# A two-layer hybrid encoder: four reordered queues, and the merge's first product begun in the delta stage

## The chip, the cores and the metric

The kernel runs on one core of a Trainium2 chip. The metric is the device time of one execution in microseconds (us).

## What is computed

One sequence of 1024 tokens, width 1024, goes through two layers. In each layer, cut to what matters here:

```
h = rmsnorm(x)
parts = h @ w_in                          # 1024 x 8464
o_a = windowed attention; o_b = differential attention
qkv = silu(conv5(c_qkv)); q, k = l2norm
o_c = rmsnorm(delta_rule forward + backward)   # 4 heads of 128
y_a = (o_a * silu(a_z)) @ w_bo_a          # 512 x 1024; y_b, y_c alike
merged = gate_a * y_a + gate_b * y_b + gate_c * y_c
x = x + merged @ w_out
```

All is float32. The delta rule is a scan over the sequence with a 128x128 state a head, made here in chunks of 128 tokens.

## The kernel before

Everything is kept with its channels on the 128 partitions and the 1024 tokens along the free axis. A product in full precision is three products of rounded parts: each operand is split into a high part (an fp32r copy) and a low part (operand minus high part). A unit is 128 output columns; its weights, 128x8x128, go by DMA to `w_stage[s]`, are split into `w_hi[s]` and `w_lo[s]` (s is the unit's parity), and a *half* of a unit is 24 matmuls of 512 columns: 8 row blocks times three products (`Side.part`, line 270). ScalarE evicts a half by `Side.out` (line 285).

A layer has six stages: projection (`project`), window attention, full attention, preparation (`prepare`), delta stage (`delta_rule`), merge (`merge_output`). Each is a `Phase`: the five engines each run their own list of instructions, ordered by semaphores, and at the stage's end all meet at a barrier (line 205). The order on each engine is written out by hand. A wait blocks all that stands behind it on that engine or queue. DMAs are issued by SyncE (`sp`) and some by ScalarE. `AHEAD` presets a stage's semaphores for work that the stage before has done.

The 66 units of `w_in` don't fit into the projection: 10 are made there, the others are *side* work that fills TensorE's waits in the other stages. The last 24 are halves of `prepare` (16 units, `half(n)`) and of `delta_rule` (8 units, halves 0 to 15). Half 0 of a stage is made by the stage before (`lead`, line 301).

**Projection.** POOL splits units 2 to 4 in a loop, multiplies three tiles by the sines (line 598), splits units 5. Here a unit index stands for a pair (s = 0, 1). DVE multiplies by the cosines and adds (lines 777, 780), ScalarE makes the high parts (line 700), DVE the low ones (line 783), for the window stage. ScalarE's evictions are `outs(i)` (line 674).

**Preparation.** Four heads. For each, DVE makes three convolutions of five taps (`taps`), ScalarE tanh, squares, roots, exponentials and evictions, in the order of the loop at line 1868; `out_half(h, n)` evicts a half and, for odd n, makes the high weights of a later unit (`high`, line 1860), for which `weights(k)` of SyncE must have landed. POOL makes the low weights (line 1742). TensorE's `total` (line 1779) wants the squares (line 1833). SyncE's queue has the puts of the products, `put_products` (six DMAs), between the loads.

**Delta stage.** DVE first inverts 32x32 blocks; the result goes to DRAM (`solved`) and comes back as block loads (lines 2012, 2015). Then a chunk's inverse is made in four block stages `blocks(c, stage)`, each followed by moves on ScalarE, and 8 steps c follow. A step on TensorE: state products (line 2174), `blocks(c+1, 0)`, v_new (line 2185), `blocks(c+1, 1)`, state updates (line 2193), in the steps of `LATE` one side half, `blocks(c+1, 2)`, outputs (lines 2204, 2206), `blocks(c+1, 3)`. Halves 1 to `EARLY - 1` come before chunk 0's blocks, three between its stages, the rest in the steps of `LATE`. SyncE loads in iteration c what step c+2 needs: 14 block loads, 4 half inputs, 4 step inputs, the last behind the stores of step c. `first` (4 x 512 KB, the gated window attention's output) overlays the second half of `h_lo`, so it is loaded after the last side half; its parts `first_hi` (ScalarE, line 2269) and `first_lo` (DVE, line 2351) and the split of the first two weight tiles of w_bo_a (POOL, lines 2110, 2112) are made in step 7.

**Merge.** For i in 0 to 11 and s in 0, 1, `product(i, s)` (line 219) is 24 matmuls of a branch with 512 rows; DVE weights it with its gate (line 2550), POOL splits the weights of i+1 behind it (lines 2453, 2455). SyncE loads gates, then weights 1 (line 2393).

## Time and profile before

| | us |
|---|---|
| median of 3 runs | 2785.14 (2784.3 to 2786.0) |
| the profiled execution | 2786.62 |
| its span, first to last instruction | 2784.8 |
| TensorE busy | 2668.5 (96%) |
| DVE, ScalarE, POOL busy | 1500.0, 1154.5, 1157.1 |
| mean granted TensorE clock | 0.988 |

PE is TensorE, PEld its weight loads, DVE VectorE, ACT ScalarE, POOL GpSimd, SP SyncE; a q behind a name is the engine's sequencer. In a timeline a row is: start in us, length in us, engine, line, operation, output<-inputs, count, and in brackets how long the engine stood idle before it and what ended that. A clock of 1.0 is 2.4 GHz, 0.5 is 1.2 GHz.

### The profile page before, as it was taken

To read this page: it belongs to the slowest core of one execution; us is meant where nothing else is said; L and a number is where in the kernel's file an instruction comes from. 1 tells how busy PE (TensorE), PEld (TensorE's weight loads), DVE (VectorE), ACT (ScalarE), POOL (GpSimd) and SP (SyncE) were. 2 spreads that over 40 slices of the span, in tenths; PEclk is the share of its full clock that TensorE was granted. 3 is DMA by queue.
4 is the path that set the end of the run, shared out by engine and by line. 5 is a ranking of instruction groups with operands and counts; after the bars stand their busy time and mean duration, and the time that the engine had idled before them with its cause. 6 is when DMAs were issued, how large, how long until landed. Compare 5 with 4: busy or idle time off the path is not lost. (4 is left out here: it accounts for less than half of the span.)

```text
span 2784.8 us, 39093 instructions
## 1 busy us (share of the span) xinstructions
PE 2668.5 (96%) x15158; PEld 2132.5 (77%) x15158; DVE 1500.0 (54%) x1835; ACT 1154.5 (41%) x1914; POOL 1157.1 (42%) x1074
## 2 busy tenths in 40 slices
PE   8999999999999989999999999999999999899998
PEld 4877777777778879778767777777777778797786
DVE  5256437776467343476244554377754854235742
ACT  3134426666365414342121444366654553244211
POOL 2555345342365440253435543634324555203533
PEclk9999999999999999999999999999999999999999
DMA  6433323222356546754244433323214655567432
GB/s 206 147 111 99 121 86 114 88 94 69 122 178 188 183 148 160 241 183 129 83 155 132 126 106 107 108 92 99 84 61 137 216 181 163 151 166 265 154 114 106
DMA packets 394072, 380.89 MB, mean 137 GB/s; under 512 B 90144, under 2 KB 332448, under 8 KB 393888
## 3 DMA queue, kind: packets, MB, share of 16 engines
q1 hardware_dynamic: 356256, 300.58, 35.9%
q10 hardware_dynamic: 37632, 77.80, 7.3%
q8 instruction: 121, 1.98, 0.3%
q14 instruction: 63, 0.52, 0.1%
HBM read 248.22 MB, written 130.09 MB: 136 GB/s over the span
## 5 line engine op out<-in xcount | busy, mean ns | idle before, releaser
L270 PE MATMUL pair<-h_hi,w_hi 128*128 128x512 f32 x1728 | 707.3, 409 | 31.4 <-ACT ev L285 21.6
L270 PE MATMUL pair<-h_hi,w_lo 128*128 128x512 f32 x1728 | 676.9, 392 | 0.0
L270 PE MATMUL pair<-h_lo,w_hi 128*128 128x512 f32 x1728 | 676.2, 391 | 0.0
L249 POOL TENSOR_TENSOR w_hi<-w_stage,masks 128x256 fp32r<-128x256 f32 x304 | 237.3, 811 | 626.3 <-PE pair L270 549.0
L270 PEld LDWEIGHTS pair<-h_hi,w_hi 128*128 128x128 f32 x1728 | 326.3, 189 | 144.8 <-issue 61.6
L270 PEld LDWEIGHTS pair<-h_hi,w_lo 128*128 128x128 f32 x1728 | 325.8, 189 | 71.6
L270 PEld LDWEIGHTS pair<-h_lo,w_hi 128*128 128x128 f32 x1728 | 326.4, 189 | 67.3 <-issue 6.1
L285 ACT ACTIVATE ev<-pair 128x512 f32<-128x512 f32 x224 | 132.8, 593 | 418.6 <-PE pair L270 370.9
L254 POOL TENSOR_TENSOR w_lo<-w_stage,w_hi 128x256 fp32r<-128x256 f32 x304 | 228.6, 783 | 6.0
L1742 POOL TENSOR_TENSOR w_lo<-w_stage,w_hi 128x256 fp32r<-128x256 f32 x128 | 150.0, 1202 | 164.3 <-ACT w_hi L1860 164.3
L1498 ACT ACTIVATE diff_p<-pair,diff_stat 128x1024 f32<-128x1024 f32 x128 | 142.9, 1117 | 124.9 <-DVE diff_stat L1600 124.7
L219 PE MATMUL pair<-h_hi,w_hi 128*128 128x512 f32 x512 | 158.5, 391 | 0.0
L219 PE MATMUL pair<-h_lo,w_hi 128*128 128x512 f32 x512 | 157.8, 389 | 0.0
L219 PE MATMUL pair<-h_hi,w_lo 128*128 128x512 f32 x512 | 157.6, 389 | 0.0
L1600 DVE TENSOR_REDUCE diff_stat<-pair 128x1 f32<-128x1024 f32 x128 | 150.3, 1216 | 1.3 <-PE pair L1367 0.6
L2455 POOL TENSOR_TENSOR w_lo<-w_stage,w_hi 128x512 fp32r<-128x512 f32 (+1 forms) x60 | 125.7, 2096 | 57.5 <-ACT w_hi L2512 54.1
L2453 POOL TENSOR_TENSOR w_hi<-w_stage,masks 128x512 fp32r<-128x512 f32 (+1 forms) x44 | 75.4, 1713 | 171.3 <-PE pair L219 151.8
L1154 DVE SCALAR_TENSOR_TENSOR win_s<-pair,band 128x768 f32<-128x768 f32 (+1 forms) x64 | 57.0, 891 | 122.7 <-PE pair L1000 122.5
L1626 DVE SCALAR_TENSOR_TENSOR diff_p<-diff_p,diff_stat,diff_p 128x1024 f32<-128x1024 f32 x64 | 98.0, 1531 | 46.0 <-ACT diff_p L1507 45.8
L1089 ACT ACTIVATE win_s<-win_s,small 128x385 f32<-128x385 f32 (+1 forms) x128 | 74.7, 586 | 107.0 <-DVE small L1159 107.0
L1562 DVE TENSOR_TENSOR diff_a_lo<-pair,diff_a_hi 128x1024 fp32r<-128x1024 f32 x64 | 78.2, 1222 | 71.2 <-ACT diff_a_hi L1520 60.7
L219 PEld LDWEIGHTS pair<-h_hi,w_hi 128*128 128x128 f32 x512 | 95.5, 188 | 21.3 <-issue 1.7
(311 smaller groups left out, 5016.1 us busy)
## 6 DMA issues: line engine op xcount, KB each, us to landing
w_stage<-in_w_in SPq DMA_DIRECT2D x132, 512.0 KB, 4.6
proj<-ev ACTq DMA_DIRECT2D x132, 512.0 KB, 2.8
gate<-proj SPq DMA_DIRECT2D x48, 512.0 KB, 3.5
prep_x<-proj SPq DMA_DIRECT2D x24, 512.0 KB, 4.0
resid<-xT SPq DMA_DIRECT2D x16, 512.0 KB, 5.9
diff_vx<-proj SPq DMA_DIRECT2D x16, 512.0 KB, 3.5
prep_g<-gc_rows SPq DMA_DIRECT2D x16, 512.0 KB, 5.1
qd_t<-prep_eg SPq DMA_DIRECT2D x16, 512.0 KB, 2.8
```

The costliest lines, as they stand in the source:

```text
L219: last = nc.tensor.matmul(pair[0:m, half, :], lhs[:, k, 0:m], rhs[:, k, half * HALF:(half + 1) * HALF], start=(k == 0 and n == 0), stop=(k ...
L249: last = nc.gpsimd.tensor_tensor(w_hi[s][:, part], w_stage[s][:, part], bcast(ones, PIECE), ALU.mult)
L254: last = nc.gpsimd.tensor_tensor(w_lo[s][:, part], w_stage[s][:, part], w_hi[s][:, part].bitcast(F32), ALU.subtract)
L270: last = nc.tensor.matmul(bank(self.bank_of(2 * k + half)), a[s][:, c, :], b[:, c, w], start=(c == 0 and n == 0), stop=(c == KC - 1 and n ...
L285: nc.scalar.activation(ev[s][:, half * HALF:(half + 1) * HALF], bank(self.bank_of(2 * k + half)), ACT.Tanh if gate else ACT.Copy, scale=0. ...
L1498: nc.scalar.activation(p[c][:], flat(pairs[c]), ACT.Exp, bias=st[:, 0, c:c + 1], accum_out=st[:, 2, c:c + 1]).then_inc(q["exped"], 1)
L1562: nc.vector.tensor_tensor(a_lo[:, :, w], by_tile(pairs[2]), a_hi[:, :, w].bitcast(F32), ALU.subtract)\
L1600: nc.vector.tensor_reduce(st[:, 0, c:c + 1], flat(pairs[c]), AX_X, ALU.max, negate=True)\
L1626: nc.vector.scalar_tensor_tensor(out=p[0][:], in0=p[1][:], scalar=st[:, 4, 0:1], in1=p[0][:], op0=ALU.mult, op1=ALU.add).then_inc(q["mixed ...
L1742: last = nc.gpsimd.tensor_tensor(w_lo[s][:, part], w_stage[s][:, part], w_hi[s][:, part].bitcast(F32), ALU.subtract)
L2453: nc.gpsimd.tensor_tensor(hi, stage, bcast(ones, kc), ALU.mult).then_inc(q[f"w_hi{s}"], 1)
L2455: nc.gpsimd.tensor_tensor(lo, stage, hi.bitcast(F32), ALU.subtract).then_inc(q[f"w_lo{s}"], 1)
```

## The change

- In the projection POOL multiplies by the sines between the two splits of pair 4, and ScalarE makes the high parts of the window's tiles before `outs(4)`.
- In the preparation SyncE issues `weights(4h+1)` ahead of the first `put_products`; ScalarE's evictions of halves 1, 2 and 3 of the first head each move forward by one or two operations.
- In the delta stage `EARLY` becomes 11 and `LATE` (2, 4), so that one more half comes before chunk 0's blocks and every later one moves forward a place. `first` and the two weight tiles are loaded at the end of SyncE's iteration 4; ScalarE makes `first_hi` at the ends of steps 5 and 6, POOL makes `first_lo`.
- TensorE makes the merge's product (0, 0): its first quarter in step 7 before the outputs, the other three after them. The merge leaves it out and finds its semaphore preset.

```diff
--- before
+++ after
@@ -158,8 +158,8 @@
 "o_out0", "o_out1", "o_put00", "o_put01", "o_put10", "o_put11"] + SIDE + ["next_in0", "next_in1",
-"next_hi", "branch_in", "branch_hi"])
-AHEAD["merge"] = {"w_lo0": 1, "w_lo1": 1, "o_hi": 4, "o_lo": 4}
+"next_hi", "next_lo", "branch_in", "branch_hi", "branch_lo"])
+AHEAD["merge"] = {"w_lo0": 1, "w_lo1": 1, "o_hi": 4, "o_lo": 4, "sum0": 1}
 SIGNALS["merge"] = ["in10", "in11", "in12", "in13", "o_hi", "o_lo",
@@ -589,13 +589,15 @@
         set_signals("win")
-        with pool.Fori(2, pairs_of_units) as i:
+        with pool.Fori(2, pairs_of_units - 1) as i:
             for s in range(2):
                 split(i, s)
+        split(pairs_of_units - 1, 0)
         pool.wait_ge(q["tables_in"], START + 48)
             nc.gpsimd.tensor_tensor(win_xr[r][:], win_xr[r][:], sin[:], ALU.mult).then_inc(q["win_sin"], 1)
+        split(pairs_of_units - 1, 1)
         for s in range(2):
@@ -693,11 +695,11 @@
         nc.scalar.activation(decay[:, 5], t2, ACT.Exp).then_inc(q["pre_act"], 1)
-        with act.Fori(4, pairs_of_units) as i:
-            outs(i)
         for r in range(3):
             nc.scalar.activation(win_hi[r][:], win_x[r][:], ACT.Copy).then_inc(q["win_hi"], 1)
+        with act.Fori(4, pairs_of_units) as i:
+            outs(i)
         for s in range(2):
@@ -1709,8 +1711,8 @@
             if h:
+                weights(4 * h + 1)
                 put_products(h - 1, 0)
-                weights(4 * h + 1)
                 load_decay(h, 0)
@@ -1868,13 +1870,13 @@
                 out_half(0, 0)
+                out_half(0, 1)
                 tanh(1, 0)
-                out_half(0, 1)
+                out_half(0, 2)
                 tanh(0, 0)
-                out_half(0, 2)
                 square(1, 0)
+                out_half(0, 3)
                 square(0, 0)
-                out_half(0, 3)
                 to_exp(0, 0)
@@ -2003,7 +2005,7 @@
     LB, GC, NEG, EL, ET = 1, 2, 3, 4, 5
-    EARLY, LATE, FIRST_WEIGHTS = 10, (1, 3, 5), 6
+    EARLY, LATE, FIRST_WEIGHTS = 11, (2, 4), 6

@@ -2084,13 +2086,14 @@
                     step_inputs(c + 2, d)
-        sp.wait_ge(q["side_sum"], START + 2 * (N_GATE - PREPARED))
-        for k in range(4):
-            sp.dma_start(first[:, k, :], gated[k]).then_inc(q["branch_in"], 16)
-        w_l = w_bo_a.rearrange("l (k p) e -> l p k e", p=P)[ds(l, 1)].rearrange("o p k e -> (o p) k e")
-        for s in range(2):
-            sp.wait_ge(q["side_lo"], START + N_GATE - PREPARED - 1 + s)
-            sp.dma_start(w_stage[s][:, 0:4, :], w_l[:, :, s * P:(s + 1) * P]).then_inc(q[f"next_in{s}"], 16)
+            if c == LATE[-1]:
+                sp.wait_ge(q["side_sum"], START + 2 * (N_GATE - PREPARED))
+                for k in range(4):
+                    sp.dma_start(first[:, k, :], gated[k]).then_inc(q["branch_in"], 16)
+                w_l = w_bo_a.rearrange("l (k p) e -> l p k e", p=P)[ds(l, 1)].rearrange("o p k e -> (o p) k e")
+                for s in range(2):
+                    sp.wait_ge(q["side_lo"], START + N_GATE - PREPARED - 1 + s)
+                    sp.dma_start(w_stage[s][:, 0:4, :], w_l[:, :, s * P:(s + 1) * P]).then_inc(q[f"next_in{s}"], 16)

@@ -2109,7 +2112,11 @@
             pool.wait_ge(q["next_hi"], START + s + 1)
-            nc.gpsimd.tensor_tensor(lo, stage, hi.bitcast(F32), ALU.subtract)
+            nc.gpsimd.tensor_tensor(lo, stage, hi.bitcast(F32), ALU.subtract).then_inc(q["next_lo"], 1)
+        for k in range(4):
+            pool.wait_ge(q["branch_hi"], START + k + 1)
+            nc.gpsimd.tensor_tensor(first_lo[:, k, :], first[:, k, :], first_hi[:, k, :].bitcast(F32), ALU.subtract)\
+                .then_inc(q["branch_lo"], 1)

@@ -2157,6 +2164,12 @@

+        def branch_part(k):
+            for n, (lhs, rhs) in enumerate(((w_hi, first_hi), (w_hi, first_lo), (w_lo, first_hi))):
+                for half in range(2):
+                    nc.tensor.matmul(pairs[0][:, half, :], lhs[0][:, k, :], rhs[:, k, half * HALF:(half + 1) * HALF],
+                                     start=(k == 0 and n == 0), stop=(k == 3 and n == 2))
+
         for n in range(1, EARLY):
@@ -2196,6 +2209,12 @@
                 blocks(c + 1, 2)
+            if not more:
+                pe.wait_ge(q["branch_lo"], START + 4)
+                pe.wait_ge(q["next_lo"], START + 1)
+                for d in range(2):
+                    pe.wait_ge(q[f"vd{d}"], START + c)
+                branch_part(0)
             for d in range(2):
@@ -2208,6 +2227,8 @@
                 blocks(c + 1, 3)
+        for k in range(1, 4):
+            branch_part(k)

@@ -2263,10 +2284,6 @@
                 moves(c + 1, 0)
-            else:
-                act.wait_ge(q["branch_in"], START + 64)
-                for k in range(4):
-                    nc.scalar.activation(first_hi[:, k, :], first[:, k, :], ACT.Copy).then_inc(q["branch_hi"], 1)
             for d in range(2):
@@ -2287,6 +2304,11 @@
                 moves(c + 1, 3)
+            if c in (NT - 3, NT - 2):
+                if c == NT - 3:
+                    act.wait_ge(q["branch_in"], START + 64)
+                for k in range(2 * (c - NT + 3), 2 * (c - NT + 3) + 2):
+                    nc.scalar.activation(first_hi[:, k, :], first[:, k, :], ACT.Copy).then_inc(q["branch_hi"], 1)
         for d in range(2):
@@ -2346,9 +2368,6 @@
                     last.then_inc(q[f"s{d}"], 1)
-        for k in range(4):
-            dve.wait_ge(q["branch_hi"], START + k + 1)
-            nc.vector.tensor_tensor(first_lo[:, k, :], first[:, k, :], first_hi[:, k, :].bitcast(F32), ALU.subtract)

@@ -2464,6 +2483,8 @@
             for s in range(2):
+                if (i, s) == (0, 0):
+                    continue
                 pe.wait_ge(q[f"w_lo{s}"], START + i + 1)
```

## Rows read from the trace of the kernel before

**Rows 1.** Waits of TensorE, whole span: line waited for, total us, times, longest

```profile
PE pair L2135 <- DMA delta_u<-solved: 11.5, 2, 6.1
PE pair L1779 <- ACT prep_t L1833: 9.4, 2, 4.7
PE pair L270 <- POOL w_lo L1742: 6.0, 4, 1.6
PE pair L270 <- PEq L205: 2.6, 6, 0.7
```

**Rows 2.** Windows: span; busy of PE, PEld, DVE, ACT, POOL; clock; DMA

```profile
156.00:160.00 4.00, 3.08 (x12) 2.88 (x13) 0.60 (x1) 1.70 (x4) 0.00 (x0) 0.57 0.31 73
1157.00:1164.00 7.00, 6.29 (x16) 5.01 (x17) 0.15 (x1) 0.00 (x0) 0.00 (x0) 0.55 0.74 239
```

**Rows 3.** Timeline at the end of layer 0's projection

```profile
117.42 2.40 POOL L575 TENSOR_TENSOR w_lo<-w_stage,w_hi 128x1024 fp32r<-128x1024 f32 x1
...
150.37 6.23 DVE L783 TENSOR_TENSOR ahead_lo<-ahead_x,ahead_hi 128x1024 fp32r<-128x1024 f32 x3 [1.56 <-ACT ahead_hi L700]
...
151.15 3.23 POOL L575 TENSOR_TENSOR w_lo<-w_stage,w_hi 128x1024 fp32r<-128x1024 f32 x1
...
156.92 1.30 PE L983 MATMUL pair<-masks,ahead_vx 128*128 128x128 f32 x5 [3.83 <-PEq L205]
```

**Rows 4.** Timeline of layer 0's preparation, first and second head

```profile
751.73 1.06 ACT L1829 ACTIVATE prep_t<-k_all 128x1024 f32<-128x1024 f32 x1 [9.22 <-DVE k_all L1941]
...
753.32 0.50 PE L270 MATMUL pair<-h_hi,w_hi 128*128 128x512 f32 x1 [1.59 <-ACT ev L285]
...
800.43 0.43 SPq L239 DMA_DIRECT2D w_stage<-in_w_in  x1
...
805.00 1.06 ACT L1860 ACTIVATE w_hi<-w_stage 128x1024 fp32r<-128x1024 f32 x1 [9.40 <-DMA w_stage<-in_w_in]
...
808.91 3.78 PE L1779 MATMUL pair<-prep_t,masks 128*128 128x512 f32 x4 [4.74 <-ACT prep_t L1833]
```

**Rows 5.** Timeline at the start of layer 0's delta stage

```profile
1019.75 0.89 PE L2135 MATMUL pair<-delta_t,delta_qm 64*32 64x32 f32 x32 [6.11 <-DMA delta_u<-solved]
...
1020.16 0.47 SPq L239 DMA_DIRECT2D w_stage<-in_w_in  x1
...
1028.42 2.83 POOL L254 TENSOR_TENSOR w_lo<-w_stage,w_hi 128x256 fp32r<-128x256 f32 x4
```

**Rows 6.** Timeline of the delta steps 5 and 6, TensorE and SyncE's queue

```profile
1112.89 2.05 PE L2174 MATMUL pair<-delta_st,k_all 128*128 128x128 f32 x16
...
1122.58 1.85 SPq L2015 DMA_DIRECT2D delta_u<-solved  x4
...
1131.03 2.05 PE L2174 MATMUL pair<-delta_st,k_all 128*128 128x128 f32 x16
...
1134.14 3.24 SPq L2089 DMA_DIRECT2D first<-gated  x4
```

**Rows 7.** Line 2015, steps' loads of delta_u, 1105 to 1130: landing

```profile
DMA to landing us min/median/max: 1.8/2.2/3.3
```

**Rows 8.** Line 2093, loads of w_bo_a behind those of first: landing

```profile
DMA to landing us min/median/max: 8.3/8.9/9.3
```

**Rows 9.** Timeline of step 7 and of the merge's start, layer 0

```profile
1145.47 3.90 ACT L2269 ACTIVATE first_hi<-first 128x1024 fp32r<-128x1024 f32 x4 [0.68 <-DMA first<-gated]
...
1150.14 0.35 PE L2204 MATMUL pair<-delta_qd,delta_st 128*128 128x128 f32 x1 [1.88 <-ACT delta_vw L2274]
...
1157.71 0.76 PE L219 MATMUL pair<-first_hi,w_hi 128*128 128x512 f32 x1 [3.76 <-PEq L205]
...
1158.86 1.68 SPq L2393 DMA_DIRECT2D w_stage<-in_w_bo_a  x2
...
1166.13 1.30 POOL L2453 TENSOR_TENSOR w_hi<-w_stage,masks 128x512 fp32r<-128x512 f32 x1 [13.79 <-PE pair L219]
...
1171.46 1.22 DVE L2550 SCALAR_TENSOR_TENSOR merged<-gate,pair 128x1024 f32<-128x1024 f32 x1 [4.16 <-PE pair L219]
```

## The prediction

> **What bounds the kernel.** The table of the profile says that TensorE is busy 96% of the span, so it idles 116 us, and the list of its waits [rows 1] shows this idle time as short waits at named places, each once or twice a layer. So time can only come from two things: a wait that goes, and the clock. The windows around the seams [rows 2] show a granted clock of 0.57 and 0.55 where it is 1.0 elsewhere: behind a wait of 3.8 us TensorE works for some us at 1.2 instead of 2.4 GHz. So I cost each part as its wait plus the work then done at half speed: charged behind a wait of 3.7 or more, not below 2.5, and in between unknown. The change adds no arithmetic: every product is still made once.
>
> **Projection's end.** The seam to the window stage stands 3.83 us on DVE's low parts, which end at 156.6 (150.37 + 6.23), and on POOL's last split, ending 154.4 [rows 3]. Both are slow because they run together: POOL's 128x1024 subtract takes 2.40 us alone and 3.23 beside DVE's. In the change POOL multiplies by the sines after pair 4's first split, at 119.8 (117.42 + 2.40), some 11 us earlier; DVE starts its chain at 128.6 as before (it waits for ScalarE's decay) and no longer for POOL, ScalarE makes the high parts before its last four evictions, and DVE's low parts are done by about 147 to 150. ScalarE's wait for the third rotation (until 143 to 144) delays the eviction of unit 8, wanted by nobody before the next one at 147.7. Pair 4's second split moves behind the sines and is ready at 132 to 134; TensorE wants it at 136.7. What ends last is then TensorE itself at 153.1, POOL at 152.7 (147.8 + 2 x 2.4). A seam that TensorE reaches last costs 0.4 (2.6 over 6 [rows 1]). Wait: 3.8 - 0.3 = 3.5. Clock: 2.8 us at half speed, 1.4. **Gain 4.9 a layer, 9.8**; bounds 2.0 (POOL still 3.2 a pass, clock still lost) and 5.2.
>
> The Trainium skill (SBUF — State Buffer, section "Who interferes with whom") says that a DVE instruction with two SBUF inputs and a GpSimd instruction that reads SBUF exclude each other for a whole instruction; the trace's 3.23 against 2.40 agrees. It also says that a DVE instruction with one SBUF input doesn't contend; by that the new POOL subtractions of the delta stage, beside DVE operations that read PSUM, stay at 2.40. By the dearer row alone they would cost 3.23, 1.7 more a layer, and the sum below would be 13.
>
> **Preparation, first head.** Today ScalarE stands 9.2 us before tanh(1,0) with the eviction of half 1 queued behind, and TensorE waits 1.59 for it; then 1.65 for the low weights made late by it, and 1.4 again at 793 [rows 1, 4]. With the eviction first half 3 starts 1.6 sooner, and the high weights, which wait for a DMA until about 750, are ready before half 4 wants the low ones: 3.2 gained, 3.4 with the hand-over. ScalarE's own chain (square, eviction 3, high weights, square) only moves by 1.2, but the second total moves by 3.5 because TensorE comes to it earlier; normalisation, products and turns follow, and half 8 waits 1.7 for low weights instead of 1.4. **The second head** starts with the longest wait, 4.74: ScalarE idles 9.40 for weights 5, issued at 800.43 behind a put of six DMAs, and square(1,1) comes behind that. Issued ahead of the puts they leave at 791.3 on the moved time scale, land 5 later, and the squares come at 800.9 and 804.3. Then the total waits 0.3; half 10 waits 2.1 for the eviction of half 8, which now follows the second square. It starts at 804.9 instead of 811.7: 6.8. And the four matmuls of the total ran at half clock, 3.78 [rows 4], and half 10 behind them in part: 1.9 more, which I take in one layer only, since the total alone gains nothing that the 6.8 doesn't hold. **Gain 8.7 + 6.8 = 15.5.** The puts leave 0.5 later and POOL and DVE are not waited for there. Bounds: 8 (both new waits longer, the clock lost as now) and 17.
>
> **Delta stage, start.** TensorE waits 6.11 (5.4 in layer 1) for the first level blocks, whose loads are issued when the solved blocks have landed [rows 1, 5]. Half 10 now lies in that wait: 5.5 us for 24 products. ScalarE issues its part of the loads behind the eviction of half 9, which ends before the solved blocks have landed, so they land as now; 0.6 is left. But every later half moves forward one place and the loads do not: half 12 needs weights 6, whose DMA is issued at 1020.16 and whose low part is ready at 1031.25 (1028.42 + 2.83). TensorE is there at 1026.6 (1019.75 + 0.6 + 5.5 + 0.6). **A new wait of 4.6**, with some 1.7 of clock. The third block stage and half 13 then end 3.2 later than half 12 does now, with one more half done: 5.5 - 3.2 - 1.7 = 0.6 in layer 0; in layer 1, where the first wait is 5.4 and would vanish, I take 2.0. **Gain 2.6**, bounds 0 and 7.
>
> **Steps.** A step with a half takes 18.14 [rows 6], so 12.6 without. Steps 0 and 1 now both lack one, while SyncE needs about 12 for a step's 22 loads (0.46 each by [rows 6] would be 10, the fourteen below take 8): 1.1 lost once, bounds 0 and 3. **The price of the early loads** is larger. SyncE issues `first` (4 DMAs, 3.24 us) and w_bo_a (2, about 1.8) at the end of iteration 4, ahead of step 7's loads. Let T be the start of step 4. SyncE is through its step inputs at T+21.2 (1134.14 - 1112.89, the same shape of step), through the new six at T+26.3, through step 7's fourteen at T+34.3 (0.46 each by the row of line 2015 and 0.81 by that of `first`: 6.5 to 11.3; I take 8, near the first), landed 2.2 later [rows 7]: T+36.5. TensorE wants them at T + 18.1 + 12.6 + 2.05 = T+32.8. **A new wait of 3.7 a layer**, and 1.7 for the clock: -5.4 a layer, -10.8; bounds 0 (only if SyncE caught up) and -14.4 a layer.
>
> **Last step and seam.** ScalarE's 3.90 of high parts leave the way of vw, which removes the 1.88. But TensorE now waits for all four low parts: high 2 and 3 at 1144.8 to 1146.8, POOL's last two at 2.40 each, 1150.6; TensorE is there at 1148.3. So 2.3 of wait, 1.35 of branch products (6 at 0.224: 24 lie between 1166.1 and 1171.5 [rows 9]), 3.8 of outputs, 4.05 of branch products, 0.4 of seam: the merge starts at 1160.2 instead of 1157.7. It then has only product (0,1), 5.4; weights 1 are issued 1.3 after the start, land 5 later and POOL needs 2 x 1.3, so (1,0) starts 9.1 after the start, **behind a new wait of 3.7**, at 1169.3 instead of 1171.4. Gain 2.1, less 1.9 for a clock that the new wait costs: 0.2 a layer, **0.4**, bounds -8 and +4 together.
>
> **Sum:** 9.8 + 15.5 + 2.6 - 1.1 - 10.8 + 0.4 = 16.4. The profiled execution took 2786.6 (span 2784.8) and would take 2770.2; the median of the runs is 1.5 below it, so 2785.1 - 16.4 = **2768.7**.
>
> **Rivals.** *The new waits keep the clock* (three a layer, 1.7 to 1.9 each): up to 11 less, 2758. For it: they are shorter than the 4.7 of [rows 4]. Against: 3.8 cost it [rows 2]. Chance 0.14. *ScalarE takes the preparation's gain back*: its order in the first head is a chain, and only 1.2 of it moves by itself; then 8 instead of 15.5, 2776. Chance 0.15. *The delta stage pays more*: step 7's small loads land like w_bo_a's behind `first`, 8.9 after issue [rows 8] instead of 2.2: the wait is 10.4 and the clock 3.4, -13.8 a layer where I have -5.4, 2785.5, no change. Chance 0.05. *Slower*: the same backlog held for 13 us, as 2.5 MB stand ahead of the fourteen: wait 14.5 and clock 3.4, -17.9 a layer, 2793.7. It decides from a landing of 8.7 us, where the 27.2 gained elsewhere is spent, and is slower by 0.2% from 11.5. Against it: loads issued 5 to 8 us after `first` find most of it landed. Chance 0.04. The Trainium skill (DMA: Bandwidth & Descriptors, section "Two DMAs through the same engine are not ordered") says that descriptors of one queue start in order, which speaks for this queueing. The 8.9 behind `first` against 2.2 alone [rows 7, 8] agrees in kind. *The change does nothing*, since everything moved was hidden: waits of 9.4 and 3.8 stand bare in [rows 3, 4]; 0.02, at 2785.
>
> **Chances.** Mine 0.60. Something under 0.2% (5.6 us) can't be told from no change. Faster by more needs a sum above 5.6: mine, the clock kept and the third case: 0.87 with the ends of their bounds taken off. Within: 0.08, slower 0.05. The range 8 times in 10: 2756 (the clock kept, and the seam at its bound) to 2783 (the preparation's gain halved and the delta stage 6 worse).
>
> **What would show it.** Right: the seam before line 983 falls from 3.8 to under 1 with the clock at 1.0; ScalarE's 9.4 for weights 5 gone, the wait at line 1779 under 1; the wait for delta_u under 1 and a new one for w_lo (line 254) of about 4; a new wait before line 2135 in step 6 of 3 to 4; a new one of 2 to 3 before the branch products; the seam under 0.5; and 3.7 for w_lo at the merge's product (1,0). Wrong: any of the three new waits absent, or one above 6; or further halved clock in the preparation.

## The result, and the profile after

The changed kernel takes **2781.03 us** (median of 20 runs, 2776.7 to 2787.7), the one before 2787.36 (20 runs of the same chips, 2781.3 to 2792.7): ratio **0.9979 [0.9972, 0.9985]**, 5.9 us less by the ratio. Foretold were 16.4 less and 2768.7; the time lies in the range of 2756 to 2783, the gain is a third of the one forecast. The profiled execution took 2783.17, span 2781.3. First its waits of TensorE, as in [rows 1]: line waited for, total us, times, longest.

```profile
PE pair L2142 <- issue: 12.9, 4, 6.2
...
PE pair L219 <- POOL w_lo L2474: 8.3, 3, 3.8
...
PE pair L2170 <- POOL first_lo L2118: 4.8, 2, 2.4
PE pair L1781 <- ACT prep_t L415: 4.5, 2, 2.5
PE pair L270 <- POOL w_lo L254: 4.4, 2, 2.7
PE pair L2142 <- DMA delta_u<-solved: 4.1, 2, 2.5
PE pair L1781 <- ACT prep_t L1835: 4.0, 2, 2.0
...
PE pair L985 <- PEq L205: 0.6, 2, 0.3
```

(L985, L1781, L1835, L2142, L2187, L2198 and L2017 are the lines 983, 1779, 1833, 2135, 2174, 2185 and 2015 of before.) Against [rows 1]: the wait for delta_u fell from 11.5 to 4.1, the one for the squares from 9.4 to 4.0, the seam of the projection is gone. New are 12.9 before the block stages ("issue": the profile names no releaser), 8.3 for the merge's low weights, 4.8 for the low parts of `first`, 4.4 for w_lo at line 254 and **4.5 for a root at L415**. The prediction has neither this last one nor the 1.3 of the 8.3 that comes later in layer 0's merge; the others it has. The timeline shows the places in layer 0:

```profile
152.32 1.07 PE L985 MATMUL pair<-masks,ahead_vx 128*128 128x128 f32 x8 [0.30 <-PEq L205]
...
796.70 3.64 PE L1781 MATMUL pair<-prep_t,masks 128*128 128x512 f32 x4 [1.94 <-ACT prep_t L1835]
799.53 1.07 PE L270 MATMUL pair<-h_hi,w_hi 128*128 128x512 f32 x1
...
807.83 1.95 PE L1781 MATMUL pair<-prep_t,masks 128*128 128x512 f32 x4 [1.99 <-ACT prep_t L415]
...
816.57 0.47 PE L270 MATMUL pair<-h_hi,w_hi 128*128 128x512 f32 x1 [1.31 <-ACT ev L285]
...
1129.43 0.88 PE L2142 MATMUL pair<-delta_t,delta_qm 64*32 64x32 f32 x32 [6.23 <-issue]
...
1149.42 0.73 PE L2170 MATMUL pair<-first_hi,w_hi 128*128 128x512 f32 x2 [2.40 <-POOL first_lo L2118]
...
1159.18 0.70 PE L219 MATMUL pair<-first_hi,w_hi 128*128 128x512 f32 x2 [0.45 <-PEq L205]
...
1168.09 0.73 PE L219 MATMUL pair<-first_hi,w_hi 128*128 128x512 f32 x2 [3.18 <-POOL w_lo L2474]
```

The seam that stood 3.83 in [rows 3] stands 0.30; the total of [rows 4] waits 1.94 instead of 4.74, but its four matmuls still take 3.64, against 1.95 for the next total: half clock. The largest new wait is at 1129.43, and a window over it (columns as in [rows 2]) shows a clock of 0.74 over 13 us, of which 6.2 are the wait:

```profile
1124.00:1137.00 13.00, 7.57 (x113) 7.15 (x114) 2.78 (x8) 4.97 (x14) 9.63 (x6) 0.74 0.55 141
```

**Waits and clock apart.** Each run comes with its span and its mean granted clock. Span x (1 - clock) is what the lower clock cost, if TensorE is the bound throughout; I call the difference the rest, the waits and the work at full speed. It also counts a low clock under which TensorE only stands, so it puts the clock's cost high and the rest low. The rest of one kernel scatters by 1.5 to 3.6 from run to run, so that a mean of 5 runs is good to about 1. Means over the runs of each kernel (the clock is given to 0.001, which is 2.8 us in one run):

| kernel | runs | span | clock | by the clock | rest |
|---|---|---|---|---|---|
| before, beside the first four below | 16 | 2785.1 | 0.9872 | 35.7 | 2749.4 |
| changed | 20 | 2779.3 | 0.9896 | 28.9 | 2750.4 |

So by this measure the changed kernel stands still for as long as the one before (+1.0, within the scatter); what it gained is the clock. The two profiles say the same: TensorE is busy 2666.0 of 2781.3 us, before 2668.5 of 2784.8, so it stands 115.3 against 116.3.

### The profile page after: what moved, and what is told of

It is laid out like the page before. It is cut to its first block and busy times, and to the rows that moved or that the text cites. A ratio compares the mean times of both kernels' runs of the same rounds, so it can differ in the third digit from the quotient of the medians.

```text
span 2781.3 us, 39093 instructions
## 1 busy us (share of the span) xinstructions
PE 2666.0 (96%) x15158; PEld 2130.8 (77%) x15158; DVE 1476.5 (53%) x1827; ACT 1154.6 (42%) x1914; POOL 1157.3 (42%) x1082
## 3 DMA queue, kind: packets, MB, share of 16 engines
q1 hardware_dynamic: 356256, 300.58, 35.7%
## 5 line engine op out<-in xcount | busy, mean ns | idle before, releaser
L254 POOL TENSOR_TENSOR w_lo<-w_stage,w_hi 128x256 fp32r<-128x256 f32 x304 | 228.1, 782 | 6.0
L1744 POOL TENSOR_TENSOR w_lo<-w_stage,w_hi 128x256 fp32r<-128x256 f32 x128 | 144.3, 1157 | 158.9 <-ACT w_hi L1862 158.9
L219 PEld LDWEIGHTS pair<-h_hi,w_hi 128*128 128x128 f32 x512 | 95.5, 188 | 21.3 <-issue 1.7
```

Source lines behind the costliest of these rows:

```text
L219: last = nc.tensor.matmul(pair[0:m, half, :], lhs[:, k, 0:m], rhs[:, k, half * HALF:(half + 1) * HALF], start=(k == 0 and n == 0), stop=(k ...
L254: last = nc.gpsimd.tensor_tensor(w_lo[s][:, part], w_stage[s][:, part], w_hi[s][:, part].bitcast(F32), ALU.subtract)
L1744: last = nc.gpsimd.tensor_tensor(w_lo[s][:, part], w_stage[s][:, part], w_hi[s][:, part].bitcast(F32), ALU.subtract)
```

## The experiments

Ratios are to the kernel before, timed on the same chip beside each; "against the changed kernel" is the difference of the ratios times 2787. The table gives all of them, with 4 to 12 runs each; the texts follow.

| kernel | median us | ratio [95%] | by the clock | rest |
|---|---|---|---|---|
| e1_projection | 2771.45 | 0.9946 [0.9933, 0.996] | 27.1 | 2743.1 |
| e2_preparation | 2778.42 | 0.9964 [0.9951, 0.9978] | 32.2 | 2743.8 |
| e3_delta_merge | 2797.09 | 1.0033 [1.0021, 1.0045] | 36.8 | 2758.9 |
| e4_early_half | 2784.30 | 0.9991 [0.9982, 1.0001] | 33.4 | 2748.8 |
| lo_each | 2777.86 | 0.9966 [0.9953, 0.9979] | 29.4 | 2746.2 |
| first_later | 2766.26 | 0.9923 [0.991, 0.9936] | 22.7 | 2740.9 |
| weights6_ahead | 2772.25 | 0.9949 [0.9936, 0.9961] | 23.8 | 2747.0 |
| raw_last | 2779.72 | 0.9968 [0.9956, 0.998] | 28.2 | 2748.7 |
| w5_first | 2775.51 | 0.9963 [0.9951, 0.9976] | 30.5 | 2744.9 |
| act_order | 2776.52 | 0.9961 [0.9948, 0.9974] | 29.4 | 2745.0 |
| puts_last | 2784.69 | 0.9995 [0.9987, 1.0004] | 32.5 | 2751.0 |
| merge_w1 | 2784.43 | 0.9987 [0.9978, 0.9996] | 29.6 | 2752.0 |
| mended | 2752.89 | **0.9882 [0.9867, 0.9897]** | 22.0 | 2728.3 |
| no_merge_mended | 2753.27 | 0.9891 [0.9876, 0.9906] | 22.0 | 2729.5 |
| qm_twice | 2786.57 | 0.9999 [0.999, 1.0009] | 32.1 | 2751.9 |

### The parts alone

Four kernels take one part of the change each, on top of the kernel before.

**e1_projection**: the first two hunks of the change (POOL's sines, ScalarE's high parts).

> The kernel before with the projection's part alone (sines between the two splits, high parts before the last evictions). My theory, that the three parts add up and each is what its stretch of the two traces says: 10 us faster (ratio 0.9964), with the seam before line 983 (or its shifted number) at 0.3 and the clock at 1.0 there. Rival, that time won at one seam is given back at the next stage since POOL, DVE and the queues are not won with it: under 4 us faster.

The seam waits 0.5, the rest falls by 6.3 (7.0 foretold for the waits), the stages projection and window are 10.4 shorter in the two layers together. The whole, 15, is more than these stages hold. In the profiled executions the other 7.1 are spread over stages that the edit doesn't touch: 1.7 in the load of x, 1.7 in layer 0's preparation and 3.1 in layer 1's delta stage (about 2 of clock in each of these two), 1.2 at the end. So a stage differs by 1 to 3.5 us between two profiles though its code is the same, and what is said below of single stages is good to no more than that.

**e2_preparation**: the hunks of the preparation.

> The kernel before with the preparation's part alone (weights ahead of the puts, evictions ahead in the first head). My theory: 6 to 7 us faster (ratio 0.9976), 4 in layer 0 and 2.5 in layer 1, not the 15.5 forecast, because ScalarE in the second head waits for decay rows and weights 6, which the one queue delivers behind the puts. Rival, that the delta or projection parts disturbed it: 12 or more faster here.

Preparation 4.3 and 2.2 shorter, rest -5.6 (and layer 0's delta stage, which it doesn't touch, 3.4 longer): the miss of the prediction's largest term is here already, with nothing else changed.

**e3_delta_merge**: all hunks of the delta stage and the merge, the two others not.

> The change without its parts in projection and preparation: delta stage and merge alone. My theory: 11 to 13 us slower (ratio 1.0043), nearly all of it the wait of 6 us before step 7's block loads and the half clock behind it, in both layers. Rival, that this part gains by itself as it was meant to (a quarter of a product in an idle time, the rest over the seam): 2 or more faster.

This part alone is **slower by 0.33%**, 9.2 us; the rest rises by 9.5. It has the wait before step 7's blocks (6.0 of the 7.3 in layer 0), 3.1 at product (1,0), 2.4 for first_lo, 1.6 for w_lo.

**e4_early_half**: one line.

```diff
-    EARLY, LATE, FIRST_WEIGHTS = 10, (1, 3, 5), 6
+    EARLY, LATE, FIRST_WEIGHTS = 11, (2, 4), 6
```

> The kernel before with the move of the side halves alone (11 early, the late ones in steps 2 and 4), with no product of the merge made ahead. My theory: 3 to 5 us faster, 0 to 1 in layer 0 and 3 to 4 in layer 1, with a wait of 1.7 to 2.7 for the low weights of the seventh unit. Rival, that the steps without a half in 0 and 1 cost what the early half gains: within 1 us of the kernel before.

The half in the gap at the start gains 2.5 (3 to 5 foretold), which can't be told from no change. So in e3, at +9.2, what costs is the early `first` with what comes with the merge's product: some 12, the difference of the two runs.

The three parts alone make -15.0, -10.0 and +9.2, -15.8 in all, where the change makes -5.9. In the stages that each edits the profiled executions do add up (-10.4, -6.5, +13.3, sum -3.6, against -3.2 for the same stages of the changed kernel). Of the 10 by which the medians don't add up 4 are clock and 3 rest in the table; the interval of the sum is about +-6. What the surplus of the parts is stays open.

### The steps: which of the new waits cost what

SyncE's queue in the changed kernel, from the end of iteration 4 on (start, length of issue):

```profile
1111.72 2.03 SPq L2092 DMA_DIRECT2D first<-gated  x4
1113.80 2.15 SPq L2096 DMA_DIRECT2D w_stage<-in_w_bo_a  x2
1115.99 2.96 SPq L2031 DMA_DIRECT2D delta_qm<-qm_t  x1
1118.99 2.45 SPq L2014 DMA_DIRECT2D delta_t<-solved  x2
1121.49 2.78 SPq L2017 DMA_DIRECT2D delta_u<-solved  x4
1124.32 0.43 SPq L2031 DMA_DIRECT2D delta_qm<-qm_t  x1
```

Step 4 begins at T = 1090.36. SyncE reaches `first` at T+21.4 (foretold 21.2) and is through the six at T+25.6 (26.3). But the fourteen block loads then take 11.7 us (two are of 256 KB, twelve of 16 KB): the first one alone 2.96, where the same load of the other direction takes 0.43 in the last row. They are through at T+37.3 (34.3), and 1.8 later TensorE goes on; it was ready at 1123.2, T+32.8 as foretold. So the wait is 6.2, not 3.7. (In the runs below that leave this place as it is, it is 4.9 to 6.2 in layer 0 and 5.1 to 6.7 in layer 1.) In that stretch the 16 DMA engines are full (last two columns: DMA share, GB/s):

```profile
1116.00:1124.00 8.00, 7.20 (x77) 6.75 (x75) 2.62 (x11) 3.28 (x7) 0.00 (x0) 1.00 1.04 338
```

What holds TensorE up is the *issue*, behind 2.5 MB that are still being moved. The landings are late for the first three of the fourteen: 8.0 after issue for the one of 256 KB, 4.0 and 5.7 for the two behind it. Those that end last land soon once they are issued (L2017, 1100 to 1130, us min/median/max):

```profile
DMA to landing us min/median/max: 1.8/2.0/4.2
```

**lo_each**: each quarter of product (0,0) waits for its own low part.

```diff
-    pe.wait_ge(q["branch_lo"], START + 4)
+    pe.wait_ge(q["branch_lo"], START + 1)
...
     for k in range(1, 4):
+        pe.wait_ge(q["branch_lo"], START + k + 1)
         branch_part(k)
```

> The changed kernel with one edit: TensorE's four quarters of product (0,0) each wait for their own low part of `first` only, not the first quarter for all four. Theory: the wait of 2.40 us before the first quarter (POOL's fourth subtraction ends at 1149.4 in the trace of the changed kernel) is bare, and goes: POOL's first subtraction is made in step 6. The parts 1 to 3 find theirs ready at 1154. Part 0 then stands on the low weights next_lo or on nothing. 2.4 a layer and up to 0.6 of clock: 5 to 6 us less than the changed kernel, 11 less than the one before (2776). Rival: the wait moves to ScalarE's v parts or to the outputs behind the first quarter (high parts and vw of step 7 come later than the quarter), and less than 2 of the 5 are gained.

The wait of 2.40 is gone in both layers and nothing takes its place; rest -4.2. By the ratios 3.6 less than the changed kernel, where 5 to 6 were foretold; the two intervals meet, so by the time alone it is not certain.

**first_later**: lo_each, and the six large loads an iteration later, behind the fourteen.

```diff
-                step_inputs(c + 2, d)
-        if c == LATE[-1]:
+        if c == LATE[-1] + 1:
             sp.wait_ge(q["side_sum"], START + 2 * (N_GATE - PREPARED))
-            for k in range(4):
-                sp.dma_start(first[:, k, :], gated[k]).then_inc(q["branch_in"], 16)
...
                 sp.dma_start(w_stage[s][:, 0:4, :], w_l[:, :, s * P:(s + 1) * P]).then_inc(q[f"next_in{s}"], 16)
+            for k in range(4):
+                sp.dma_start(first[:, k, :], gated[k]).then_inc(q["branch_in"], 16)
+        for d in range(2):
+            if c + 2 < NT:
+                step_inputs(c + 2, d)
```

> The changed kernel with lo_each's edit, and the loads of `first` and of w_bo_a issued an iteration later, behind step 7's fourteen block loads and its half inputs (w_bo_a first); ScalarE's first_hi 0 and 1 in step 7 behind the moves of the third block stage, 2 and 3 behind the last moves. Theory (the six large loads hold up the issue of the fourteen small ones: 11.7 us for them in the changed kernel against some 8 elsewhere): the wait of 6.2 and 5.8 before the first block stage of step 7 goes, with its 6.8 us at half clock; of 9 a layer some 1 stays: 14 to 18 less than lo_each, 2760. Rival 1: the fourteen loads take 10 or more in any case, since SyncE is late by its 22 loads a step, and a wait of 3 or more stays. Rival 2: `first` now lands so late that the quarters wait 5 or more for first_lo and the gain is given back.

12.0 less than lo_each (0.9923 against 0.9966; 14 to 18 foretold). The fourteen loads take 7.6 us, 1110.88 to 1118.48, as the 8 of the prediction, and the wait before step 7's blocks is gone. What now stands behind the large loads is slow in its turn: two loads of 256 KB that take 0.38 and 0.36 a step earlier (L2048, `delta_at`) take 1.20 and 3.05. TensorE's waits from 1100 to 1180:

```profile
PE pair L219 <- POOL w_lo L2480: 3.4, 2, 3.1
PE pair L2198 <- ACT delta_u L2264: 3.2, 1, 3.2
...
```

The second is rival 2's price at another place. ScalarE, in order, stands 4.13 for `first`, with the eviction of step 6's outputs and the last move of step 7's blocks behind it:

```profile
1132.86 2.01 ACT L2272 ACTIVATE first_hi<-first 128x1024 fp32r<-128x1024 f32 x2 [4.13 <-DMA first<-gated]
...
1136.90 0.77 ACT L2264 ACTIVATE delta_u<-pair 64x256 f32<-64x256 f32 x2 [0.52 <-ACT delta_qd L2309]
```

And the clock: over the window 1124 to 1137, 0.74 in the changed kernel, it is now 1.00, though TensorE also stands 3.2 at its end. Two fifths of the gain (6.2 of 15.7 by the table, against the changed kernel) is clock.

**weights6_ahead**: FIRST_WEIGHTS 7 instead of 6.

> The changed kernel with the weights of unit 6 of the delta stage loaded ahead of the put of the solved blocks (seven instead of six at the stage's start). Theory: the new wait for w_lo behind chunk 0's block stages (1.7 and 2.7 us) stands on this load's late issue, and goes; 2 to 6 us less than the changed kernel, with the clock. Rival: w_stage comes free too late for it (the split of unit 4's weights) so that SyncE stands before the put of the solved blocks, these land later, and the wait for the first blocks (2.5 and 1.6 now) grows by what was saved or more: no change, or slower by up to 6.

The wait for w_lo is gone, the one for the first blocks did not grow (2.17 instead of 2.52): the load of 512 KB ahead of the put of the solved blocks holds nobody up. In all 8.4 less than the changed kernel, where 2 to 6 were foretold: rest -3.4, near the 1.7 and 2.7 of the wait in the two layers, and clock -5.1, more than this wait explains. TensorE's waits from 1005 to 1045, before with the changed kernel 2.5, **1.7 for w_lo**, 1.1:

```profile
PE pair L2142 <- DMA delta_u<-solved: 2.2, 1, 2.2
PE pair L2142 <- ACT delta_u L2263: 1.1, 1, 1.1
```

**merge_w1**: weights(1, s) first in the merge's queue, ahead of the gates.

> The changed kernel with the merge's weights(1,0) and (1,1) issued first in SyncE's list, ahead of g_raw and the gates (the two gates take 1 us of issue and 1 MB ahead of them). Theory: the wait of 3.2 and 3.9 for w_lo at product (1,0) stands on their landing; they are issued 1.3 and land up to 2 sooner, and it falls to 0 to 1.5; with the clock behind it 3 to 8 us less than the changed kernel. Rival: the gates land later by as much, DVE weights product (0,0) later, and the pair of banks it holds is wanted by (1,0) or the one after: the wait only changes its name.

The rival was right: 2.2 more than the changed kernel by the ratios, which is no certain difference, and not 3 to 8 less. The weights land sooner, the gates later, and TensorE waits in turn 2.1 for DVE's weighting and 2.1 for the low weights of the next unit (1155 to 1200):

```profile
PE pair L219 <- DVE merged L2571: 2.1, 1, 2.1
PE pair L219 <- POOL w_lo L2474: 2.1, 1, 2.1
```

### The preparation: what took the second head's gain

ScalarE in the changed kernel, second head of layer 0:

```profile
792.78 1.06 ACT L1862 ACTIVATE w_hi<-w_stage 128x1024 fp32r<-128x1024 f32 x1 [6.64 <-DMA w_stage<-in_w_in]
...
797.84 1.06 ACT L1835 ACTIVATE prep_t<-prep_yq 128x1024 f32<-128x1024 f32 x1 [1.20 <-DVE prep_yq L1949]
...
800.45 1.06 ACT L1846 ACTIVATE prep_eg<-prep_g 128x1024 f32<-128x1024 f32 x1 [1.07 <-DMA prep_g<-gc_rows]
...
804.20 1.06 ACT L1862 ACTIVATE w_hi<-w_stage 128x1024 fp32r<-128x1024 f32 x1 [2.20 <-DMA w_stage<-in_w_in]
805.28 1.28 ACT L411 ACT_TABLE_LOAD   x1
806.57 1.11 ACT L415 ACTIVATE prep_t<-pair,prep_eps 128x1024 f32<-128x1024 f32 x1
...
813.45 1.06 ACT L1846 ACTIVATE prep_eg<-prep_g 128x1024 f32<-128x1024 f32 x1 [1.42 <-DMA prep_g<-gc_rows]
```

The 9.40 of [rows 4] became 6.64: weights 5 are issued at 785.45 and taken up 7.3 later, not 5. That did little harm. On the time scale of before (5.6 later, which the stages ahead have gained) the squares come at 801.2 and 803.5, foretold 800.9 and 804.3, and half 10 begins at 805.2, foretold 804.9. The rows of before for the same places:

```profile
811.70 1.42 PE L270 MATMUL pair<-h_hi,w_hi 128*128 128x512 f32 x1
...
819.19 1.88 PE L1779 MATMUL pair<-prep_t,masks 128*128 128x512 f32 x4
```

So **6.5 are gained when half 10 begins** (799.53 instead of 811.70, less 5.6; foretold 6.8), and 7.9 a few matmuls into it, since half 10 of before ran longer at half clock; there the prediction's 8.7 end. Then two operations stand for a DMA, and the root at 806.57 behind them is what TensorE waits 1.99 for; the exponential at 813.45 holds the eviction behind it, 1.31. The next total begins with 5.7 gained, and the stage ends with 4.1: **3.8 were given back**. In layer 1 it is 6.3 when half 10 begins (6.8 foretold) and 2.5 at the end, with waits of 2.03, 2.50 and 0.63 at the same places.

**raw_last**: the four `raw_t` puts of each product behind the next loads.

> The changed kernel with four of the six DMAs of every put of the preparation (those of raw_t) issued after the loads of the next weights and decay instead of ahead of them. Theory A, the second head's gain of 6.8 that did not come stands in the one queue of DMAs (the load of prep_g comes at 796.1 behind the puts, its exponential then waits for it, and the total behind that): the waits of 1.99, 1.31 and 1.94 in the second head fall to under 1 each, 2 to 5 us a layer, 4 to 8 in all. Theory B, ScalarE's chain of squares, evictions and exponentials is full by itself and the loads are only the last named: waits move by under 1, no change within 2 us. Slower if raw_t's buffer comes free later for the next product.

Waits of 2.2, 2.1 and 1.3 instead of 1.9, 2.0 and 1.3: moving 128 KB and 4 us of issue does nothing there; decay's load leaves at 795.8, as in the changed kernel, since it waits for the put of the second product to land. By the ratios 3.1 less than the changed kernel, rest -1.7, neither of them certain. So theory B by the waits; but it did not show yet that ScalarE's chain was full.

**act_order**: two operations moved on ScalarE, in heads 1 to 3.

```diff
     to_exp(0, h)
-    out_half(h, 1)
+    side_out(act, 8 * h + 1)
 to_root(1, h)
+if h:
+    high(4 * h + 2)
 to_root(0, h)
-to_exp(1, h)
 if h:
     out_half(h, 2)
+to_exp(1, h)
```

> The changed kernel with two moves on ScalarE in heads 1 to 3: the high weights of unit 4h+2 behind the root of the first total instead of ahead of it, and the second exponential (which stands 1.4 for its DMA) behind the eviction of half 8h+2 instead of ahead of it. Theory A (behind half 10 the new waits of 1.99 and 1.31 in layer 0, 2.50 and 0.63 in layer 1, stand on ScalarE's order, in which a root and an eviction stand behind operations that wait for a DMA): both go, 2.5 to 3.3 a layer, 5 to 7 us less than the changed kernel, 2774. Theory B (the DMA engines are full there and set the head's length in any case): what is saved comes back as a wait for low weights of unit 6 (POOL gets its high part 2 later) or for the products, and the time moves by under 2 us.

Theory A, with 5.0 less than the changed kernel by the ratios and a rest of -5.4. Both waits are gone, in both layers, and nothing came back; the stage is 7.2 and 5.2 shorter than before instead of 4.1 and 2.5. Its waits from 790 to 825, against 2.0, 1.9 and 1.3 in the changed kernel:

```profile
PE pair L1781 <- ACT prep_t L1835: 2.2, 1, 2.2
```

ScalarE still waits for its decay (1.62) and the weights are no sooner; they only have nothing behind them that TensorE wants:

```profile
803.88 1.12 ACT L415 ACTIVATE prep_t<-pair,prep_eps 128x1024 f32<-128x1024 f32 x1
...
806.00 1.04 ACT L1862 ACTIVATE w_hi<-w_stage 128x1024 fp32r<-128x1024 f32 x1
```

**w5_first**: `weights(4h+1)` ahead of the load of the next head's tap input as well.

> The changed kernel with the load of weights(4h+1) of the preparation issued ahead of the 512 KB load of the next head's tap input (it stood behind it, and behind its wait for DVE's taps). Its landing for unit 5 falls from 792.8 to under 789, ScalarE's high weights follow the eviction of half 8 at once, and the first square of the second head ends before TensorE asks for the total. Theory (the second head's clock of squares is DVE's chain of taps and products, busy without a gap from 778 to 806 in the changed kernel's trace): the wait of 1.94 before the total goes, but half 10 waits as much more for the eviction behind the second square, which DVE holds till 797.8; half 10 starts where it does, the stage is shorter by 0 to 2 a layer, the time within 3 us of the changed kernel (2778 to 2782). Rival (the landing of 7.3 us where I had 5 is what cost the gain): half 10 starts 2 to 3 sooner a layer, 5 to 8 us in all.

Mixed. High weights 5 are made at 787.60 instead of 792.78, and half 10 begins no sooner for it, as the theory had it (it waits 1.0, in layer 1 2.0, for the eviction ahead of it); but the total's wait of 1.9 did not go: ScalarE's first tanh of the head now waits 5.27 for DVE's taps (until 794.85), so the squares end where they did. DVE, busy without a gap from 778 to 806, comes next there. What I had not foreseen is the gain behind half 10: 4.5 less than the changed kernel by the ratios, 5.5 less rest, with preparation 5.7 shorter than before in both layers. Everything that SyncE issues behind comes about 2 sooner (decay at 794.21 instead of 796.12, weights 6 at 795.70 instead of 797.46), ScalarE stands for neither, and the waits of 1.99 and 1.31 are gone here too. Two ways to the same 5 us, then: let nothing urgent stand behind a landing, or let it land sooner.

**puts_last**: the put of the first product and its raw pieces behind the second one's and the decay's load.

> The changed kernel with the put of the first product (512 KB) and its four raw pieces issued behind the put of the second one and the load of the next decay. Theory A (the queue's content ahead of the decay's load sets when it lands, and ScalarE's chain stands on it): the decay is issued and lands 2 sooner, ScalarE's waits of 1.07 and 1.42 for it go, and 1 to 2 a layer with them: 2 to 4 us. Theory B (the weights of unit 6, at 804.2, end the chain's waits anyway and come no sooner, as the same bytes stand ahead of them): no change within 2 us.

Slower than the changed kernel by 4.5. Decay is taken up without a wait, but weights 6 now stand behind 640 KB of puts: issued at 800.60 instead of 797.46, ScalarE waits 6.18 for them and TensorE 4.2 for the root (790 to 825):

```profile
PE pair L1786 <- ACT prep_t L415: 4.2, 1, 4.2
```

**qm_twice**: one more put of 512 KB a product, to a tensor that nothing reads. It is meant to tell bytes from issues.

```diff
+    for target in (qm_t, spare_t):
-    sp.dma_start(qm_t[d, h], QM[d][:]).then_inc(...)
+        sp.dma_start(target[d, h], QM[d][:]).then_inc(...)
```

> The changed kernel with every put of a first product made twice, the second copy to a DRAM tensor that nothing reads: one DMA of 512 KB more for each of the eight products, same issue cost as the first (0.5 us). Theory (bytes bind: at the some 300 GB/s of this stretch 512 KB are 1.7 us): what stands behind it lands 1.7 later for the first product and 3.4 for the second; the wait for the root in the second head grows from 2.0 and 2.5 to 4 or more and the last one from 1.3 and 0.6 to 3 or more, 3 to 5 a layer, 6 to 12 with the clock and the later heads: 2787 to 2793. Rival (the issue and the order bind, bytes are hidden): landings move by the 0.5 of one issue each, the time by under 3.

Between the two. Decay is taken up at 801.91 instead of 800.45 (+1.5) where the issue accounts for 0.7, and the waits in the second head grow from 2.0 and 1.3 to 3.0 and 1.9, in layer 1 from 2.5 to 4.8 with the last one gone. In all +5.6 by the ratios, +4.7 by the means of the table (1.5 rest, 3.2 clock), a little under the 6 to 12 of the theory and above the rival's 3; with an interval of about +-3 it excludes neither. By the waits, bytes bind in part there, and the engines are full (790 to 795 in the changed kernel):

```profile
790.00:795.00 5.00, 4.75 (x21) 3.59 (x20) 4.93 (x6) 2.22 (x3) 1.08 (x2) 1.00 1.10 379
```

The Trainium skill (DMA: Bandwidth & Descriptors, section "Where 436 GB/s comes from") gives some 358 GB/s as one core's share of HBM and 435 for the fabric. Of these windows the 338, at a DMA share of 1.04, lies under the first, and the 379, at 1.10, above it and under the second.

### The parts together, and the moved product by itself

**mended** has the edits of lo_each, first_later, weights6_ahead, act_order and w5_first.

> The changed kernel with five edits together: lo_each's, first_later's, weights6_ahead's, act_order's and w5_first's. Theory (each of them takes away a wait of its own at another place, so they add up but for the clock): from the changed kernel 5 for the low parts and 10 more for the later loads of `first` (first_later as a whole gave 15), 5 to 9 for weights 6, 5 to 7 for ScalarE's order in the preparation and the earlier weights 5: 25 to 31 less than the changed kernel, 2750 to 2756, ratio to the one before 0.987 to 0.989. Rival: a wait removed early only lets TensorE meet the next one sooner (delta_u in step 6, w_lo at product (1,0)), and less than 20 of it comes: 2761 or more.

**2752.89, ratio 0.9882**: 1.2% faster than the kernel before, 0.97% than the changed one, 27 us, inside the 25 to 31 foretold. TensorE's waits from 1000 to 1160, where the changed kernel has 2.5, 1.7, 1.1, 6.2, 2.4, 0.4 and 3.2:

```profile
PE pair L219 <- POOL w_lo L2483: 3.6, 1, 3.6
PE pair L2145 <- DMA delta_u<-solved: 2.2, 1, 2.2
PE pair L2201 <- ACT delta_u L2267: 1.6, 1, 1.6
PE pair L2145 <- ACT delta_u L2267: 1.1, 1, 1.1
...
```

**no_merge_mended** has the same projection, preparation and early half, but nothing of product (0,0) moved.

> The kernel before with the changed projection, the changed preparation (with act_order's and w5_first's edits), EARLY 11, LATE (2, 4) and weights 6 ahead, but nothing of the merge's product moved: `first` and the two weight tiles are loaded behind the last iteration's loads, their parts made in step 7, product (0, 0) made in the merge. Theory (the moved product is worth only the wait of 1.9 before step 7's outputs and what the merge's start has of waits, less the new wait for w_lo at (1,0)): within 4 of mended on the slower side, 2754 to 2760. Rival 1: the moved product is worth 5 or more, since it fills the wait at the seam and in step 7 that would cost the clock. Rival 2: it is worth nothing or costs: this run is as fast as mended or faster.

**2753.27, 0.9891 against 0.9882**, that is 2.5 us, with intervals of +-0.0015 on each (4 us): no difference can be told. The profile says why:

```profile
PE pair L219 <- PEq L205: 3.8, 1, 3.8
PE pair L2209 <- ACT delta_vw L2279: 3.3, 1, 3.3
PE pair L2140 <- DMA delta_u<-solved: 2.5, 1, 2.5
```

Without the move TensorE stands 3.8 at the seam and 3.3 before step 7's outputs. With it, it stands 3.6 for w_lo and 1.6 for a move, and the rest is 1.2 lower, within the scatter. The moved product fills two waits, runs into two others a few us later and returns nothing that a measurement can tell.

## Why the prediction was right or wrong

In the profiled executions, both layers together, where the time went:

| term | foretold | measured |
|---|---|---|
| projection's end | -9.8 | -10.0 |
| preparation | -15.5 | -6.6 |
| delta stage, start | -2.6 | -4.0 |
| steps (1.1 and 10.8) | +11.9 | +16.5 |
| last step and seam | -0.4 | +0.2 |
| merge's second wait for w_lo | none | +0.7 |

- **Projection: right**, in mechanism and size, by the profile. e1 shows it alone.
- **Preparation: wrong.** The step that failed is the end of "The second head": the gain was booked where half 10 starts, as if nothing behind it could take it back. Up to there the account held in size, 6.5 and 6.3 for 6.8 twice, and 7.9 for the 8.7 with the clock. Inside it two errors cancelled: the weights "land 5 later" was 7.3 and the total waited 1.9 instead of 0.3, but the 2.1 that half 10 was to wait for the eviction did not come. Then 3.8 and 3.7 in the two layers were given back, where ScalarE's root and eviction stand behind operations that wait for a DMA. In before these came with slack, since TensorE was late; moved 6 us forward they were bare. act_order shows it: with the order changed both waits are gone, and the stage is 7.2 and 5.2 shorter. The rival "ScalarE takes the preparation's gain back" (8 instead of 15.5) comes nearest, by its size; its place was wrong, it named the first head's chain, where 3.7 were gained and 3.4 foretold.
- **Delta stage, start: right in kind.** The first wait fell, but to 2.5 and 1.6 and not to 0.6; w_lo's is new, and it is 1.7 and 2.7 where I had 4.6. weights6_ahead takes it away.
- **Steps: the right wait at the right place, mis-sized.** The term is "step 7's fourteen", taken as 8 us of issue. It was 11.7, above even the dearer of the two readings given (11.3), since the issue of the loads is slow while the 2.5 MB ahead of them are moved. first_later, with nothing large ahead, has 7.6. The whole loss lies in step 6: it takes 21.3 and 20.7 us in the two layers where a step without a half takes 12.7, so 8.6 and 8.1 for the 5.4 foretold. In layer 0 that is 6.2 of wait instead of 3.7 and 2.4 of clock instead of 1.7 (the clock was halved for 6.8 us, part of them while TensorE stood). The 1.1 lost once in the first steps did not show. Of the rival "the delta stage pays more" the mechanism was wrong: it wanted the last loads to land 8.9 after issue. Only the first of the fourteen came near that, 8.0; TensorE went on 1.8 after the last one's issue ended.
- **Last step and seam: right**, 2.40, 0.45 and 3.2 to 3.9 for 2.3, 0.4 and 3.7. POOL's subtractions for `first_lo` take 2.35 each, as the prediction's sum has them, and not 3.23.
- **Clock.** By the means over the runs the clock gave 6.8 and the rest took 1.0. That a wait of 3.8 costs it was as in the text. That one below 2.5 does not, was wrong: behind the 1.94 at 796.70 the clock is 0.50, and in lo_each behind a wait of 2.17 at the same place it is 1.00:

```profile
797.00:800.00 3.00, 3.00 (x5) 1.01 (x4) 2.93 (x4) 1.54 (x2) 0.00 (x0) 0.50 0.81 247
796.50:799.50 3.00, 2.84 (x8) 1.42 (x9) 2.93 (x4) 1.54 (x2) 0.98 (x1) 1.00 0.64 232
```

The first row is the changed kernel's, the second lo_each's. So too with longer ones: 3.2 at 1137 in first_later kept it, 3.2 at 1168 in the changed kernel (0.62 from 1168 to 1172) did not. Which of the waits between 2 and 4 cost the clock cannot be foretold from these runs, and its cost scatters by 3 us from one run of the changed kernel to the next.

Of the signs that the prediction gives for itself, the wait at line 1779 (1.9, not under 1), the one for delta_u (2.5, not under 1) and the new wait before line 2135 (6.2, and above 6 was to mean wrong) came out against it. The profiles' shares (3.2 by the table's sum) and the ratio (5.9) differ by what one run differs from another. The range held since its upper end was drawn for such a case, the preparation's gain halved and the delta stage 6 worse; measured were 8.9 and 3.2 worse.

## What to carry to other kernels

A wait that is moved forward uncovers all that stood behind it with slack: go on reading each queue behind the point where the gain is booked, until the stage ends, and ask of every operation that waits for a DMA what stands behind it on its engine. Large loads put ahead of small ones on a queue can cost more than their own issue: here the issue of fourteen small ones took 11.7 us behind them and 7.6 without; load them behind. Time the moved piece alone, too: here the merge's product, the most laborious of the edits, returned nothing that four runs of each could tell, and the kernel without it is 1.1% faster by the plain reorderings.

## What the runs showed of the hardware

- The issue of a DMA of 256 KB that takes 0.36 to 1.46 in the steps before took 2.96 with 2.5 MB ahead of it and the 16 engines full; two of 16 KB took 2.45 (0.98 elsewhere). The first landed 8.0 after its issue, the two 4.0 and 5.7, the eight of 16 KB that end the two groups 2.0 to 4.2. That this would be the same from ScalarE's queue was not tried; the Trainium skill (DMA: Bandwidth & Descriptors, section "Issuing engines are not separate DMA queues") says that DMAs of all engines run on the same 16 and interleave, and that another engine only saves issue time.
- The clock cost the kernel before 34.9 us in the runs beside mended, and mended 22.0: 12.9 of its gain of 33 are clock by that sum. By the two profiles TensorE stands 94.3 us instead of 116.3 and is busy 2657.7 instead of 2668.5, so 22.0 came from its waits and 10.8 from faster work: with the waits of the bound engine removed, about half as much again came from the clock.
